# A hybrid GLA and sliding-window layer: the v and g projections of each GLA head as seven products of quarters, with x sums and weight sums

**Trace summary.** The page is one execution under the profiler, slowest core; times in us unless marked ns, Lnnn a source line. Parts: engine busy times, 40 slices in busy tenths (PEclk is TensorE's granted clock), DMA queues, the critical chain, the costliest instruction groups (busy, mean ns, idle before and its releaser), DMA issues.

```text
span 2605.0 us, 38072 instructions; the slowest of 8 cores (2594.6 to 2605.0 us)
## 1 busy us (share of the span) xinstructions
PE 2526.3 (97%) x13456; PEld 1256.7 (48%) x13456; DVE 1461.3 (56%) x1732; ACT 780.8 (30%) x1533; POOL 306.3 (12%) x288
## 2 busy tenths in 40 slices
PE   6999999999999999999998999999999999999997
PEld 3545666344444444444443677344444444444443
DVE  3544453576564554554579444575565465465478
ACT  2324554333303303303303555433311401401400
POOL 2100000000130120220220000000022022021020
PEclk9999999999999999999999999999999999999998
DMA  9785445744455456366389644742755455456463
GB/s 143 109 127 81 78 83 126 143 120 91 88 113 115 80 117 116 76 122 116 70 151 190 128 82 81 157 140 52 146 97 130 82 97 130 84 95 129 90 121 129
DMA packets 85893, 288.10 MB, mean 111 GB/s; under 512 B 34384, under 2 KB 53456, under 8 KB 54352
## 3 DMA queue, kind: packets, MB, share of 16 engines
q0 software_dynamic: 46464, 211.34, 47.2%
q1 hardware_dynamic: 39248, 74.34, 9.3%
HBM read 467.08 MB, written 23.07 MB: 188 GB/s over the span
## 4 chain that ended last, share of the span: by engine, by line
PE 88%; DVE 4%; issue 3%; ACT 3%; DMA 2%; DVEq 0%; POOL 0%; ACTq 0%; POOLq 0%; SPq 0%
PE psum L426 28%; PE psum L764 27%; PE psum L683 27%; PE psum L491 2%; ACT spare L822 2%; DVE racc L1080 1%; DMA wring<-w_kv 1%; DMA rexu<-w_gate 1%; DVE rext L1077 1%; PE psum L659 1%; DMA xreg<-rexu 1%; PE psum L619 1%; ACT rext L822 0%; DVE racc L1077 0%; PE psum L447 0%
## 5 line engine op out<-in xcount | busy, mean ns | idle before, releaser
L426 PE MATMUL psum<-xreg,wring 128*128 128x512 bf16 x1792 | 405.3, 384 | 9.9 <-DMA wring<-w_kv 5.6
L426 PE MATMUL psum<-wring,xreg 128*128 128x256 bf16 (+1 forms) x2592 | 350.4, 294 | 1.9 <-DVE rexu L1080 1.9
L1077 DVE TENSOR_TENSOR racc<-racc,psum 128x1024 f32<-128x1024 f32 (+1 forms) x210 | 235.0, 1134 | 174.7 <-PE psum L764 167.5
L683 PE MATMUL psum<-xreg,wring 128*128 128x512 bf16 x1392 | 319.4, 379 | 0.8 <-ACT misc L822 0.8
L764 PE MATMUL psum<-wring,xreg 128*128 128x512 bf16 x1408 | 308.6, 379 | 0.0
L426 PEld LDWEIGHTS psum<-wring,xreg 128*128 128x128 bf16 x2592 | 250.3, 98 | 93.4 <-issue 15.1
L426 PEld LDWEIGHTS psum<-xreg,wring 128*128 128x128 bf16 x1792 | 174.6, 99 | 220.0 <-issue 27.1
L764 PEld LDWEIGHTS psum<-wring,xreg 128*128 128x128 bf16 x1408 | 137.8, 98 | 166.1
L683 PEld LDWEIGHTS psum<-xreg,wring 128*128 128x128 bf16 x1392 | 136.1, 98 | 165.3 <-issue 1.3
L1031 ACT COPY misc<-psum 128x512 f32<-128x512 f32 x58 | 33.9, 585 | 605.5 <-PE psum L683 605.4
L683 PE MATMUL psum<-rext,spare 128*128 128x512 bf16 x928 | 209.8, 379 | 0.7 <-DVE spare L1077 0.7
(11 more groups left out here) (154 smaller groups left out, 2877.1 us busy)
## 6 DMA issues: line engine op xcount, KB each, us to landing
wring<-w_up POOLq DMA_DIRECT2D x64, 1024.0 KB, 9.5
wring<-w_down POOLq DMA_DIRECT2D x60, 1024.0 KB, 8.4
wring<-w_gla POOLq DMA_DIRECT2D x26, 1024.0 KB, 9.3
racc<-x_own SPq DMA_DIRECT2D x16, 1024.0 KB, 14.1
y<-racc SPq DMA_DIRECT2D x15, 1024.0 KB, 15.1
rext<-r_saved SPq DMA_DIRECT2D x12, 1024.0 KB, 7.2
xreg<-xT_prev POOLq DMA_DIRECT2D x16, 512.0 KB, 24.6
xreg<-xT_own POOLq DMA_DIRECT2D x16, 512.0 KB, 18.9
```

The lines of the kernel that those rows point to most:

```text
L426: ins = h.matmul(out, lhsT=lhs(kc), rhs=rhs(kc), start=kc == 0, stop=kc == 15)
L683: ins = h.matmul(bk[:, :], lhsT=left[:, kc * 128:(kc + 1) * 128], rhs=right[:, kc, :], start=kc == 0 and before is None, stop=kc == 7, ski ...
L1077: return h.tensor_tensor(out, in0, in1, op)
```

**Old kernel.**

- time, median of 3 (lowest to highest): 2602.42 us (2601.34 to 2602.76)
- the profiled execution: 2606.53 us, span 2605.0 us
- PE (matmul) busy: 2526.3 us, 97%
- PEld (weight load) busy: 1256.7 us, 48%
- DVE busy: 1461.3 us, 56%
- ACT busy: 780.8 us, 30%
- POOL busy: 306.3 us, 12%
- mean granted clock of the eight cores: 0.991 to 0.995

**Computes.**

```python
def reference(x, w_in, ...):               # x (4, 4096, 2048), w_in (2048, 4368)
    proj = einsum('bsd,de->bse', x, w_in[l])
    q_g, k_g, v_g, g_g, gk_lo, q_s, k_s, v_s = split(proj, ...)   # 512, 512, 1024, 1024, 16, 1024, 128, 128
    gk = log_sigmoid(gk_lo @ w_gk2 + b_gk) / 16
    gla_out = gla_mixer(q_g, k_g, v_g, gk, g_g)    # 4 heads, dk 128, dv 256
    swa_out = swa_mixer(q_s, k_s, v_s, sinks)      # 16 query heads of 64, window 128
    x = layer_norm(ALPHA * x + concat(gla_out, swa_out) @ w_out)
    hdn = square(relu(x @ w_up)); x = layer_norm(ALPHA * x + hdn @ w_down)

def gla_mixer(q, k, v, gk, g_out, norm_w):         # state carried over chunks of tokens
    o_t, state = chunked_linear_attention(q, k, v, cumsum(gk))
    o = o * rsqrt(mean(o * o) + eps)
    return o * norm_w * silu(g_out)
```

**Change tried.** The inputs of v and g of a head are seen as one product of x (two halves of the tokens by two halves of the 2048 inner rows) with [w_v | w_g] (the same two inner halves by v and g). Its four result quarters are made from seven products of quarters: four use sums of x quarters (`t_one`, `t_two`, `t_four`, and `t_three`, which overwrites an x quarter), four use sums of weight quarters (`g_one` and `g_three` on GpSimd, `g_two` and `g_four` on VectorE). Each product is 4 token tiles x 8 inner tiles = 32 matmuls of 128x256 in two units, so that a head has 224. ScalarE copies three of the products from PSUM, and VectorE adds the copies to others. Since `t_three` overwrites the x quarter, the right halves of k and q are computed from it with a weight half that is the sum of both halves (`ksums`, GpSimd), and 1 MB of x is loaded again before the second half of the sliding-window queries. The sigmoid's exp, ln and exp run in pairs of tiles; the gating of a chunk comes one chunk later; a bank held for a further product is skipped in the turn. The lists of units are woven at other rates.

```diff
         out.append(unit)
+        if unit[0] in ("sigma", "silu", "shrink"):
+            continue
+        weight = 2 if unit[0] in ("kproj", "qproj") else 1
         for i, (side, rate) in enumerate(lights):
+            rate *= weight
             debt[i] += rate
             while debt[i] >= 1.0:
...
 def gla_order(hd):
-    o = [("kproj", hd, 0), ("kproj", hd, 1), ("qproj", hd, 0), ("qproj", hd, 1)]
-    return o + [("vproj", hd, tq) for tq in range(4)] + [("gproj", hd, tq) for tq in range(4)]
+    o = [("kproj", hd, 0)] + ([("sigma", hd - 1, 1)] if hd else []) + [("kproj", hd, 1)]
+    o += [("silu", hd - 1, 2), ("silu", hd - 1, 3)] if hd else []
+    o += [("shrink", hd, 0), ("qproj", hd, 0), ("shrink", hd, 1), ("qproj", hd, 1)]
+    o += [("vg", hd, "m1", 0), ("vg", hd, "m2", 0), ("vg", hd, "m1", 1), ("vg", hd, "m2", 1), ("vg", hd, "m5", 0), ("vg", hd, "m5", 1),
+          ("vg", hd, "m6", 0), ("vg", hd, "m3", 0), ("vg", hd, "m6", 1), ("vg", hd, "m3", 1), ("vg", hd, "m7", 0), ("vg", hd, "m7", 1),
+          ("sigma", hd, 0), ("vg", hd, "m4", 0), ("silu", hd, 0), ("silu", hd, 1), ("vg", hd, "m4", 1)]
+    return o
 
 
 def chunk_order(hd):
-    return iter([("attn", hd)] + [("chunk", hd, t) for t in range(8)])
+    return iter([("attn", hd)] + [("chunk", hd, t) for t in range(8)] + [("gating", hd, 7)])
 
 
...
+def first_half(g):
+    return (0, 1) if g else (1, 0)
 
 
...
+    at = [i for i, unit in enumerate(o) if unit[0] == "sproj"]
+    for i, what in ((6, "four"), (5, "three"), (4, "two"), (3, "one")):
+        o.insert(at[i] + 1, ("tsum", what))
     o += list(old)
     b0, b1 = band_order(0), band_order(1)
     g0, g1, g2, g3 = [chunk_order(hd) for hd in range(4)]
-    o += weave(gla_order(0), (b0, 0.75))
-    o += weave(gla_order(1), (b0, 0.4), (g0, 1.0)) + list(g0)
-    o += weave(gla_order(2), (b0, 0.3), (g1, 1.0)) + list(g1) + list(b0)
-    o += weave(gla_order(3), (g2, 1.0)) + list(g2)
+    o += weave(gla_order(0), (b0, 0.36))
+    o += weave(gla_order(1), (b0, 0.23), (g0, 0.48))
+    o += weave(gla_order(2), (b0, 0.2), (g1, 0.48)) + list(b0)
+    o += weave(gla_order(3), (g2, 0.48)) + [("sigma", 3, 1), ("silu", 3, 2), ("silu", 3, 3)]
...
+        both = [misc[:, 0:1024], misc[:, 1024:2048]]
+        t_one = RA[:, 8192:12288].rearrange("p (k t) -> p k t", k=8)
+        t_two = RA[:, 16384:20480].rearrange("p (k t) -> p k t", k=8)
...
+            def close(i):
+                going_on.remove(i)
+                oldest.remove(i)
+                oldest.append(i)
+
+            def right_half(bk, p, hd, f):
+                name = ("wkq", p, hd)
+                for kc in range(8):
+                    h.matmul(bk[:, :], lhsT=wtile(name, f, kc), rhs=XV[p][:, kc, 512:1024], start=kc == 0, stop=False)
+                for kc in range(8):
+                    ins = h.matmul(bk[:, :], lhsT=both[f][:, kc * 128:(kc + 1) * 128], rhs=XV[p][:, 8 + kc, 512:1024], start=False, stop=kc == 7)
+                return ins
+
             def kproj(p, hd, half):
+                w = slot(("wkq", p, hd), 128)
+                if (hd, half) == (0, 0):
+                    oldest.extend((uses[0] + i) % 8 for i in range(8))
+                bk = bank(("kproj", p, hd, half), ("kdT", p, hd, half))
+                going_on.add(place["kproj", p, hd, half])
                 if half == 0:
                     h.wait_ge(*ring_at(("wkq", p, hd)))
-                w = slot(("wkq", p, hd), 128)
-                bk = bank(("kproj", p, hd, half), ("kdT", p, hd, half))
-                full(chain16(bk[:, :], lambda kc: w[:, kc, :], lambda kc: XV[p][:, kc, half * 512:(half + 1) * 512]), "kproj", p, hd, half)
+                    full(chain16(bk[:, :], lambda kc: w[:, kc, :], lambda kc: XV[p][:, kc, 0:512]), "kproj", p, hd, half)
+                else:
+                    if hd == 0:
+                        h.wait_ge(*at("t_three", p))
+                    h.wait_ge(*at("k_both", p, hd))
+                    full(right_half(bk, p, hd, 0), "kproj", p, hd, half)
+
+            def shrink(p, hd, half):
+                close(place["kproj", p, hd, half])
 
             def qproj(p, hd, half):
                 w = slot(("wkq", p, hd), 128)
                 bk = bank(("qproj", p, hd, half), ("qtT", p, hd, half))
-                full(chain16(bk[:, :], lambda kc: w[:, 16 + kc, :], lambda kc: XV[p][:, kc, half * 512:(half + 1) * 512]), "qproj", p, hd, half)
+                if half == 0:
+                    full(chain16(bk[:, :], lambda kc: w[:, 16 + kc, :], lambda kc: XV[p][:, kc, 0:512]), "qproj", p, hd, half)
+                else:
+                    h.wait_ge(*at("q_both", p, hd))
+                    full(right_half(bk, p, hd, 1), "qproj", p, hd, half)
+
+            def vg(p, hd, m, i):
+
+                key = ("vg", p, hd, m, i)
+                if m == "m1":
+                    if i == 0:
+                        h.wait_ge(*ring_at(("wv", p, hd)))
+                    bk, left, right = bank(key, ("gcopy", p, hd, m, i)), xquarter(p, 0, 0), gquarter(("wv", p, hd), 0)
+                    going_on.add(place[key])
+                elif m == "m2":
+                    bk, left, right = bank(key, ("v_d", p, hd, i)), xquarter(p, 1, 0), gquarter(("wv", p, hd), 1)
+                elif m == "m5":
+                    h.wait_ge(*at("g_one", p, hd))
+                    if hd == 0:
+                        h.wait_ge(*at("t_one", p))
+                    bk, left, right = bank(key, ("gcopy", p, hd, m, i)), t_one, g_one(p, hd)
+                    going_on.add(place[key])
+                elif m == "m6":
+                    h.wait_ge(*at("g_two", p, hd))
+                    if hd == 0:
+                        h.wait_ge(*at("t_two", p))
+                    bk, left, right = over(key, ("vg", p, hd, "m1", i), ("gcopy", p, hd, m, i)), t_two, gquarter(("wv", p, hd), 0)
+                elif m == "m3":
+                    h.wait_ge(*at("g_four", p, hd))
+                    bk, left, right = over(key, ("vg", p, hd, "m5", i), ("v_d", p, hd, 2 + i)), xquarter(p, 1, 1), gquarter(("wv", p, hd), 1)
+                    close(place[key])
+                elif m == "m7":
+                    h.wait_ge(*at("g_three", p, hd))
+                    bk, left, right = over(key, ("vg", p, hd, "m6", i), ("gadd", p, hd, i)), xquarter(p, 0, 1), gquarter(("wg", p, hd), 0)
+                else:
+                    if hd == 0:
+                        h.wait_ge(*at("t_four", p))
+                    bk, left, right = over(key, ("vg", p, hd, "m7", i), ("silu", p, hd, 2 + i)), t_four(p), gquarter(("wg", p, hd), 1)
                 for j in range(2):
+                    t = 2 * i + j
+                    for kc in range(8):
+                        ins = h.matmul(bk[:, j * 256:(j + 1) * 256], lhsT=left[:, kc, t * 128:(t + 1) * 128], rhs=right[:, kc * 256:(kc + 1) * 256], start=kc == 0 and (m == "m2" or j == 0 and m in ("m1", "m5")), stop=kc == 7, skip_group_check=m != "m2")
+                full(ins, *key)
+
+            def silu(p, hd, i):
+                if i >= 2:
+                    close(place["vg", p, hd, "m4", i - 2])
...
+            def vg(p, hd, m, i):
+                if m in ("m1", "m5", "m6"):
+                    if m == "m1" and hd:
+                        h.wait_ge(*at("v_d", p, hd - 1, 2 + i))
+                    elif m == "m5" and hd:
+                        h.wait_ge(*at("silu", p, hd - 1, i))
+                    elif m == "m6":
+                        h.wait_ge(*at("v_d", p, hd, i))
+                    h.wait_ge(*at("ps", "vg", p, hd, m, i))
+                    done(h.copy(c22_of(p, hd, i) if m == "m5" else cs_of(p, hd, i), seat["vg", p, hd, m, i][:, :]), "gcopy", p, hd, m, i)
+
+            def sigma(p, hd, k):
+                tf = [tmpf[(2 + i) % 4] for i in (2 * k, 2 * k + 1)]
+                for n, i in enumerate((2 * k, 2 * k + 1)):
+                    if k == 0:
+                        h.wait_ge(*at("gadd", p, hd, i))
+                        src = c22_of(p, hd, i)
+                    else:
+                        h.wait_ge(*at("ps", "vg", p, hd, "m4", n))
+                        src = seat["vg", p, hd, "m4", n][:, :]
+                    h.wait_ge(*(at("kdT", p, hd, n) if k else at("qtT", p, hd, n)))
+                    done(act(tf[n], src, AF.Exp, scale=-1.0), "sig_e", p, hd, i)
+                for n, i in enumerate((2 * k, 2 * k + 1)):
+                    h.wait_ge(*at("sig_e", p, hd, i))
+                    done(act(tf[n], tf[n], AF.Ln, bias=1.0), "sig_l", p, hd, i)
+                for n, i in enumerate((2 * k, 2 * k + 1)):
+                    h.wait_ge(*at("sig_l", p, hd, i))
+                    done(act(tf[n], tf[n], AF.Exp, scale=-1.0), "sig", p, hd, i)
 
...
+            def tsum(p, what):
+                if what == "one":
+                    h.wait_ge(*at("xown0", p))
+                    h.wait_ge(*at("xown1", p))
+                    if p == 1:
+                        h.wait_ge(*at("y2", 0, 0))
```

(164 more changed lines are left out.)

72 lines of the change are left out of this document (33 added, 39 removed).

**Forecast.** The prediction took TensorE to bound the stretch where the change acts, with the added work on other engines fitting beside it. It summed 2602.4 - 29.0 (removed matmuls) + 3.5 (new short waits) to about 2577 us, range 2567 to 2592.

**Outcome.** Change in run time: +2.6%.

The kernel became slower: 2671.5 us (median of 4, 2663.2 to 2675.5) against 2601.9 us, a ratio of 1.0265 with a 95% interval of 1.0238 to 1.0291. Some executions on eight cores have a lower granted clock on one die, whatever the kernel; they are left out of every comparison, which leaves one execution (2641.3 us) of the run without the reload and two of the run with the x quarter restored.

What follows compares the result with a forecast made beforehand.

Steps and rivals of the forecast that it cites:

- TensorE bounds the stretch, and removed matmuls shorten it: 1500 to 1550 us: TensorE busy 49.50 of 50 us, so 256 vanished v and g matmuls save 29.0 us one for one.
- The added work lies off TensorE, and all three engines have room: Per head: VectorE about 6.8 us (plus 16 a pass), GpSimd about 18, ScalarE some 2.3, all fitting in 45 us.
- 3 to 4 us for new short waits: Allowance for waits on t_three before k's first right half, g_two before the third product, and the reloaded x.
- The prediction's strongest way to a slower kernel: GpSimd's sums or VectorE's queue delay products some 4 us in eight heads, clock falls: about 2610 us; chance of slower 0.05.
- Gating later gives back idle time at the end of head 3: Between 400 and 450 us: later gating and steadier chunks may return part of 4.5 us idle and the 0.93 clock.
- the pure saving: v and g products, seven instead of eight: 256 matmuls fewer at 113.4 ns each, 29.0 us.

Runs made afterwards that it cites:

- the run with the x quarter restored: Changed kernel with all weight sums on VectorE, t_three before t_two, and one VectorE addition restoring the overwritten x quarter instead of the reload: 2613.4 and 2616.6 us.

**Why the prediction was wrong.**

The forecast was 2577 us (2567 to 2592), and the kernel took 2671.5 us against 2601.9. The main cause is that GpSimd's new weight sums hold up VectorE at every change of head, so that TensorE waits for what VectorE should have delivered. With these sums cut to 8 columns (so that the output is not the reference's), and all matmuls and all VectorE and ScalarE work left in, the kernel took 2614.6 us; with nothing but these sums added to the kernel before, it went from 2601.1 to 2653.5 us. A second cause, worth 25 to 30 us, is the 1 MB of x that is loaded again in each pass.

- **TensorE bounds the stretch, and removed matmuls shorten it: right.** 256 matmuls of 128x256 vanished. With the sums narrow, the reload out and `t_three` early, TensorE was busy 25.8 us less than before (2500.5 against 2526.3 us) where 29.0 us were forecast, and the time was 2587.4 us, 0.5% under the kernel before. In the changed kernel the busy time fell by only 10.7 us, as more matmuls ran at a lower granted clock (a mean of 0.979 on the slowest core, 0.991 before).
- **The added work lies off TensorE, and all three engines have room: the step that failed.** The prediction added up busy times engine by engine, some 18 us of GpSimd and 6.8 us of VectorE in a head's 45 us, as if the two were independent. The trace shows them tied: two VectorE instructions of 0.69 us that read two SBUF tiles took 4.36 and 4.56 us beside two GpSimd sums of 4.23 and 4.34 us. An instruction with one operand in PSUM kept its 0.69 us beside a sum of 4.06 us. Standing still made up 60.8 us of VectorE's busy time: with the sums narrow the same 1788 instructions took 1516.8 us instead of 1577.6. GpSimd itself had the room: it was busy 107.1 us more, 13.4 us a head and not 18, and no v or g matmul waited for a sum (0.0 us idle before all 1792). What came late was other work. The load ahead of the g sums in GpSimd's queue waits for a weight slot that falls free with the last v and g products of a head, so the sums run just when VectorE has the gate products, the masks and the next k to do. VectorE's program has a fixed order, so k's product and the masked scores behind them are late as well, and matmuls wait up to 3.4 us at a time.
- The Trainium skill, "SBUF — State Buffer", section "Who interferes with whom", says that a VectorE instruction with two SBUF inputs contends with a GpSimd instruction that reads SBUF, and that one with at most one SBUF input, outside the two-port modes, doesn't. The trace agrees: 4.36 us for 0.69 us with two SBUF inputs, an unchanged 0.69 us with one of them in PSUM.
- **The trace before already showed it.** The prediction took mean durations, 3.03 us for 1024 columns on GpSimd and 1019 ns for 1024 on VectorE, and doubled them. The first was a mixture of sums that ran free and sums that were held up: the median was 2.13 us and the longest 4.22 us. The second was a mixture of shapes, 58 additions of 1024 columns (691 ns) and 15 of 4096 (2288 ns): 2048 columns took VectorE 1.21 us, not 2.0, and an x sum of 4096 columns that met no GpSimd sum 2.28 us, not 4.1. Timelines of VectorE and GpSimd in the kernel before:

```profile
707.86 2.28 DVE L1077 TENSOR_TENSOR rext<-rext,xreg 128x4096 bf16<-128x4096 bf16 x1
710.06 4.21 DVE L1077 TENSOR_TENSOR misc<-wring,spare 128x4096 bf16<-128x4096 bf16 x1
...
708.34 9.99 POOL L1540 TENSOR_TENSOR wring<-wring 128x1024 bf16<-128x1024 bf16 x3 [7.91 <-DMA wring<-w_down]
```

  The two VectorE sums of 4096 columns have the same shape. The first had begun when GpSimd's began and took 2.28 us; the second ran wholly beside them and took 4.21 us. GpSimd was held up as well: its three sums took 9.99 us, not three times 2.13. In the MLP this costs next to nothing: TensorE was busy 795.66 of the 800 us from 580 to 1380.
- **3 to 4 us for new short waits, among them `t_three` and the reload: two terms far too small.** `t_three` alone made TensorE wait 15.3 us at the start of pass 1's heads: VectorE was behind with the layer norm of pass 0 until 1458 us, and two of the x sums took 5.95 and 5.53 us beside GpSimd's sums instead of 2.28. With GpSimd's sums narrow this wait was 4.8 us, so most of it belongs to the main cause. The reloaded x was there in time, and no matmul waited for it. But its 1 MB comes in a stretch that is full of residual and weight loads, the transposes of head 3's gated chunks landed after 24.9 us (median) instead of 7.2, and the slowest core waited 19.2 us in pass 0 and 18.8 us in pass 1 for a bank held by a gating. Which core is hit varies (38.0 us in all on the slowest core, 22.9 and 5.5 us on two others of the same execution), and the slowest sets the time. Leaving the reload out gave 2641.3 us (one execution); in a kernel with the sums on VectorE it was worth 25 us (2640.1 against 2613.4 and 2616.6 us). In the three profiles of kernels without it the median landing was 6.3 to 10.8 us on every core, in the three with it 9.7 to 31.8 us. How the DMA engines share out the transfers was not looked at.
- **The prediction's strongest way to a slower kernel: near in kind, too small.** GpSimd's sums or VectorE's queue were to hold the products back some 4 us in each of eight heads, which with a lower clock was to give 2610 us (the 32 us alone give 2609, so the clock was priced at about nothing). It was not the products that were held, but the changes of head did cost about that much: TensorE was idle 20.3 and 20.7 us in the 200 us of head changes of the two passes, 3.2 and 3.3 us before the change. The end of head 3 and the wait for `t_three` came on top, and so did the clock. TensorE was busy 15.1 us longer than in the kernel with the sums narrow, the reload out and `t_three` early (2515.6 against 2500.5 us), for the same 13200 matmuls. In the wait of 19.2 us the granted clock fell to its 1.2 GHz level (0.50), and the 16 matmuls behind it took 5.04 us, the next such 16 at 2.4 GHz 3.63 us:

```profile
480.24 0.58 PE L737 MATMUL psum<-racc,misc 64*128 64x512 bf16 x1 [19.18 <-DVE rexu L1202]
480.76 5.04 PE L473 MATMUL psum<-xreg,wring 128*128 128x512 bf16 x16
...
487.63 3.63 PE L473 MATMUL psum<-xreg,wring 128*128 128x512 bf16 x16
```

- **Gating later gives back idle time at the end of head 3: not seen in the changed kernel.** PE was busy there for only 28.75 of 50 us. With the sums narrow, no reload and `t_three` early the stretch from 430 to 480 us came to 46.31 us busy at a clock of 0.97, against 42.17 us at 0.90 in the kernel before. That kernel has the later gating and several other differences, so this is only a hint.

Put together, the sums (57 us) and the reload (30 us) explain more than the 69.6 us that were lost, and the rest is the saving that shows once they are gone. What stays open is how the last 14 us between 2587.4 us and the 2572.9 us of the pure saving (2601.9 - 29.0) divide: waits for the chunk's state on ScalarE (10.8 us, 2.4 before) are the largest item seen. What the early `t_three` is worth by itself was not measured. How much of the 57 us is hold-up and how much is that somebody has to make the sums was only bounded: on VectorE they cost 28 us, in a kernel with `t_three` early and no reload.

**What to carry to other kernels.**

Before giving GpSimd elementwise work, look at what VectorE does in the same microseconds: if it reads two SBUF tiles, the work isn't off the path, and VectorE's in-order queue passes the delay on. A mean duration that lies far above the shortest of its shape is itself a sign; ask for the minimum, the median and the neighbours on the other engine. A small extra transfer into a stretch where loads and transposes already fill the DMA engines is paid by the core that comes last, so read the spread of the cores and not one core alone.

**What the runs showed of the hardware.**

- A GpSimd sum of 128x2048 bf16 (4.07 to 4.34 us) stopped a VectorE instruction with two SBUF operands for its whole length; two in a row stretched four mask products from 1.89 to 9.22 us.
- The hold-up goes both ways: GpSimd's sum of 128x1024 took 2.13 us (median) and up to 4.22 us beside VectorE's sums in the kernel before, and one of 128x2048 took 5.91 us beside VectorE's x sums, where the shortest took 4.06.
- The same bf16 sum of 128x2048 took 1.21 us on VectorE.
- A VectorE instruction with one operand in PSUM kept its 0.69 us beside a GpSimd sum of 4.06 us.
- In a pair of kernels that differ by one added load of 1 MB in each pass (in place of one VectorE addition), the median landing of the transposes between SBUF tiles beside it was 7.5 to 10.8 us on the eight cores without the load and 16.9 to 31.8 us with it, and the spread of the cores grew from 7 and 12 us to between 22 and 32 us.
